# Value products of two groups at once, with 512 moving columns, in a two-layer mixer block

**Profile.** The page is one execution under the profiler, slowest core; times in us unless marked ns, Lnnn a source line. Parts: engine busy times, 40 slices in busy tenths (PEclk is TensorE's granted clock), DMA queues, the critical chain, the costliest instruction groups (busy, mean ns, idle before and its releaser), DMA issues.

```text
span 1775.2 us, 23665 instructions
## 1 busy us (share of the span) xinstructions
PE 1704.3 (96%) x9592; PEld 1254.4 (71%) x9592; DVE 909.2 (51%) x1619; ACT 599.4 (34%) x1097; POOL 72.6 (4%) x118
## 2 busy tenths in 40 slices
PE   8999999999998999999999999999999999989897
PEld 8878888888887887888887868888854444333232
DVE  6354554554567455564447767575852333323234
ACT  6433333333333432444344644574411111101012
POOL 0000000000000010101100000000002000000001
PEclk9999999999999999999999999999999999999999
DMA  8322222222231322333323123212789999999996
GB/s 312 138 77 88 80 87 75 101 83 74 105 107 48 107 95 90 116 121 114 102 90 119 49 95 143 95 72 85 286 317 410 420 420 421 420 420 421 420 421 271
DMA packets 53183, 333.46 MB, mean 188 GB/s; under 512 B 9036, under 2 KB 9212, under 8 KB 16337
## 3 DMA queue, kind: packets, MB, share of 16 engines
q1 hardware_dynamic: 44464, 305.84, 44.2%
q0 software_dynamic: 8464, 25.03, 4.2%
q10 hardware_dynamic: 144, 1.05, 0.1%
HBM read 327.37 MB, written 5.32 MB: 187 GB/s over the span
## 4 chain that ended last, share of the span: by engine, by line
PE 76%; DMA 13%; DVE 5%; ACT 3%; issue 2%; SPq 0%; ACTq 0%; DVEq 0%
PE PJ L675 17%; PE PJ L677 17%; PE PJ L676 17%; PE PJ L2917 7%; DMA m_b<-in_w_moe 6%; DMA m_a<-in_w_moe 5%; PE PJ L2948 3%; PE PB L2565 2%; DMA m_d<-in_w_moe 2%; PE PB L2969 1%; PE PB L2463 1%; PE PB L2550 1%; ACT w_hi L932 1%; PE PB L2513 1%; DVE w_lo L1471 1%
## 5 line engine op out<-in xcount | busy, mean ns | idle before, releaser
L675 PE MATMUL PJ<-hT_hi,w_hi 128*128 128x512 f32 (+1 forms) x864 | 341.8, 396 | 3.5 <-DVE x L1693 3.5
L677 PE MATMUL PJ<-hT_hi,w_lo 128*128 128x512 f32 (+1 forms) x864 | 330.5, 382 | 0.0
L676 PE MATMUL PJ<-hT_lo,w_hi 128*128 128x512 f32 (+1 forms) x864 | 329.7, 382 | 0.0
L1471 DVE TENSOR_TENSOR w_lo<-w_raw,w_hi 128x1024 fp32r<-128x1024 f32 (+1 forms) x224 | 228.1, 1032 | 152.7 <-ACT w_hi L932 151.7
L932 ACT ACTIVATE w_hi<-w_raw 128x1024 fp32r<-128x1024 f32 (+1 forms) x224 | 196.5, 900 | 27.0 <-PE PJ L677 20.6
L675 PEld LDWEIGHTS PJ<-hT_hi,w_hi 128*128 128x128 f32 x864 | 162.5, 188 | 44.7 <-issue 13.0
L677 PEld LDWEIGHTS PJ<-hT_hi,w_lo 128*128 128x128 f32 x864 | 162.4, 188 | 32.7
L676 PEld LDWEIGHTS PJ<-hT_lo,w_hi 128*128 128x128 f32 x864 | 162.8, 188 | 31.1 <-issue 2.2
L987 ACT ACTIVATE sc<-sc,stats 128x256 f32<-128x256 f32 (+2 forms) x80 | 43.4, 542 | 328.7 <-DVE stats L1554 328.7
L2165 DVE SCALAR_TENSOR_TENSOR msl<-th,PJ 128x256 f32<-128x256 f32 x32 | 13.5, 421 | 197.2 <-ACT th L1384 197.2
L675 PE MATMUL PJ<-w_hi,hT_hi 128*128 128x256 f32 x384 | 111.3, 290 | 0.0
(11 more groups left out here) (477 smaller groups left out, 2861.1 us busy)
## 6 DMA issues: line engine op xcount, KB each, us to landing
w_raw<-in_w_all SPq DMA_DIRECT2D x92, 1024.0 KB, 4.8
m_b<-in_w_moe SPq DMA_DIRECT2D x74, 1024.0 KB, 27.3
m_a<-in_w_moe SPq DMA_DIRECT2D x60, 1024.0 KB, 27.0
m_c<-in_w_moe SPq DMA_DIRECT2D x20, 1024.0 KB, 27.1
m_g<-in_w_moe SPq DMA_DIRECT2D x10, 1024.0 KB, 26.7
m_d<-in_w_moe SPq DMA_DIRECT2D x10, 1024.0 KB, 27.4
m_f<-in_w_moe SPq DMA_DIRECT2D x9, 1024.0 KB, 27.0
m_e<-in_w_moe SPq DMA_DIRECT2D x9, 1024.0 KB, 26.7
```

What stands on the lines that cost most here:

```text
L675: pe.matmul(dst, lh, rh, start=start, stop=False)
L676: pe.matmul(dst, lh, rl, start=False, stop=False)
L677: return pe.matmul(dst, ll, rh, start=False, stop=stop)
L1471: dve.tensor_tensor(w_lo[:, n % SPLIT, j * w:(j + 1) * w], w_raw[:, n % RAW, j * w:(j + 1) * w], w_hi[:, n % SPLIT, j * w:(j + 1) * w].bit ...
```

**Starting point.**

| what the profile shows | value |
|---|---|
| time of the profiled execution | 1777.11 us |
| its span | 1775.2 us |
| TensorE busy (matmuls) | 1704.3 us, 96% |
| VectorE busy | 909.2 us, 51% |
| ScalarE busy | 599.4 us, 34% |
| chain that ended last | PE 76%, DMA 13%, DVE 5%, ACT 3%, issue 2% |
| matmuls of 128x256, `PJ<-w_hi,hT_hi` (v, one of three) | x384, mean 290 ns |
| granted TensorE clock | 0.995 |

**Task.**

```python
for i in range(DEPTH):                      # 2 layers
    h = rmsnorm(x, norm_g[i])
    proj = h @ w_in[i]                      # 512x1024 by 1024x(q, k, v, q_mem, z)
    # layer 0: q, k, v each 1536 wide; layer 1: q, k each 768 wide (rotary), v 1536 wide
    main = fox_attention(q, k, v, ...) if i == 0 else retention(q, k, v)
    memo = mem_cross_attention(q_mem, mem_n, w_mem_kv[i])
    x = x + (concatenate([main, memo]) * silu(z)) @ w_out[i]
```

**Change tried.** For each pair of groups (2 and 3, 4 and 5, 6 and 7) the v weights now come together, in the even group: panel `va` holds 512 columns for the first half of the depth, panel `v` 512 columns for the second half. A `va` step starts the sum in its PSUM tile and the `v` step two steps later ends it, so each such step is two row tiles x 4 parts of the depth x 3 = 24 matmuls of 512 columns. The number of panels and of steps stays: an even group has ten steps ahead of its output panel in layer 0 and an odd one six (before eight and eight), in layer 1 eight and four (before six and six). ScalarE copies a finished tile out in two halves, one for each group; a third buffer `v3` holds the values of groups 3 and 7. Softmax slots and retention stages are put on the steps anew, the rotation of an odd group in layer 1 comes one step earlier, and in an output step with one slot VectorE adds the tile to x ahead of the gate and the splits of a finished head.

```diff
--- before.py
+++ after.py
@@ -98,9 +98,10 @@
             elif layer == 0:
                 panel("q", 2, layer=layer, g=g)
                 panel("k", 2, layer=layer, g=g)
-                panel("v", 2, layer=layer, g=g)
             else:
                 panel("rqk", 2, layer=layer, g=g)
+            if g >= 2 and g % 2 == 0:
+                panel("va", 2, layer=layer, g=g)
                 panel("v", 2, layer=layer, g=g)
             panel("z", 2, layer=layer, g=g)
             return steps[first:]
@@ -124,16 +125,16 @@
             elif g == 1:
                 attach(range(u0 + 2, u0 + 10), new)
             elif g == 7 and layer == 0:
-                attach(range(u0 + 50, u0 + 58), new)
+                attach(range(u0 + 52, u0 + 58), new)
             elif layer == 0 or g == 2:
                 attach(range(u0 + 8 * g - 6, u0 + 8 * g), new)
             if layer == 1 and g == 7:
-                retain(g, 0, new[5])
+                retain(g, 0, new[3])
             if g >= 2 and g < 7:
                 first = len(steps)
                 panel("o", 4, layer=layer, g=g - 2)
                 if layer == 0:
-                    attach(range(u0 + 8 * g, u0 + 8 * g + 2), steps[first:])
+                    attach(range(u0 + 8 * g, u0 + 8 * g + (4 if g == 6 else 2)), steps[first:])
                 elif g == 2:
                     attach(range(u0 + 16, u0 + 18), steps[first:first + 2])
                 if layer == 1:
@@ -176,7 +177,7 @@
         return g["w_out"][L][r0:r0 + 256].reshape(2, P, D)
     if kind == "o2":
         return g["w_out_2"][0][256 * pn["g"]:256 * pn["g"] + 256].reshape(2, P, D)
-    width = 256
+    width, ks = 256, range(KD)
     if kind in ("kmT", "vm"):
         w, cols = g["w_mem_kv"][pn["src"]], [256 * pn["half"] + (MEM_W if kind == "vm" else 0)]
     elif L == 2:
@@ -192,12 +193,15 @@
         elif mem:
             cols = [qm + 256 * pn["g"]]
         elif L == 0:
-            cols = [{"q": 0, "k": MAIN_W, "v": 2 * MAIN_W}[kind] + m]
-        elif kind == "v":
+            cols = [{"q": 0, "k": MAIN_W, "va": 2 * MAIN_W, "v": 2 * MAIN_W}[kind] + m]
+        elif kind in ("va", "v"):
             cols = [MAIN_W + m]
         else:
             width, cols = 128, [m // 2, MAIN_W // 2 + m // 2]
-    return [[w[k * P:(k + 1) * P, c:c + width] for c in cols] for k in range(KD)]
+        if kind in ("va", "v"):
+
+            width, ks = 512, ks[0:KD // 2] if kind == "va" else ks[KD // 2:]
+    return [[w[k * P:(k + 1) * P, c:c + width] for c in cols] for k in ks]
 
 
 def packed_panel(np, pn, g):
@@ -213,7 +217,7 @@
     count = {"act": 0, "dve": 0}
     for st in steps:
         who = "dve" if st["kind"] in ("z", "o", "o2", "gz", "ac", "ab") else "act"
-        count[who] += 1
+        count[who] += {"va": 0, "v": 2}.get(st["kind"], 1)
         st["freed"] = (who, count[who])
 
     out_steps = [s for s, st in enumerate(steps) if st["kind"] in ("o", "o2")]
@@ -247,7 +251,7 @@
 
     def rotated_at(s):
 
-        return [r for r in rope_steps if s == r + (2, 3)[steps[r]["c"]]]
+        return [r for r in rope_steps if s == r + ((2, 3), (1, 2))[steps[r]["g"] % 2][steps[r]["c"]]]
 
     def in_middle(st):
 
@@ -310,6 +314,7 @@
         x, _ = at("x", [P, NT, D], offset=top[0] - 16384 + SCRATCH)
         top[0] += 4 * NT * D
         m_g, _ = at("m_g", [P, PANEL], offset=top[0] - 4 * PANEL)
+        v3, _ = at("v3", [P, NT, 256], offset=top[0] - 6 * PANEL)
         cst, o_c = at("cst", [P, C_END])
         gbc, o_gbc = at("gbc", [P, D])
         tab0, _ = at("tab0", [P, 2, S], offset=o_gbc)
@@ -329,6 +334,10 @@
         qT, o_q = at("qT", [P, 2, 2, S])
         kT, _ = at("kT", [P, 2, 2, S])
         v, _ = at("v", [P, 2, NT, 256])
+
+        def v_of(g):
+
+            return v3 if g % 4 == 3 else v[:, g % 2]
         mT_hi, _ = at("mT_hi", [P, KD, NM], F32R, offset=o_q)
         mT_lo, _ = at("mT_lo", [P, KD, NM], F32R, offset=o_q + 4 * KD * NM)
         zs, o_z = at("zs", [P, 2, 2, S])
@@ -1024,7 +1033,7 @@
             def evacuate(s):
                 st = steps[s]
                 L, kind, c, pj = st["layer"], st["kind"], st["c"], PJ[s % 2]
-                if kind in ("o", "o2", "ac", "ab"):
+                if kind in ("o", "o2", "ac", "ab", "va"):
                     return
                 act.wait_ge(mm_done, s + 1)
                 if kind in ("cq", "ck", "cv"):
@@ -1074,8 +1083,10 @@
                 elif kind == "k":
                     act.activation(kT[:, g % 2, c, :], pj[:, 0:S], ACT.Copy).then_inc(freed_act, 1)
                 elif kind == "v":
-                    act.activation(v[:, g % 2, 2 * c:2 * c + 2, :].rearrange("p a b -> p (a b)"), pj[:, 0:S],
-                                   ACT.Copy).then_inc(freed_act, 1)
+                    for odd in range(2):
+                        act.activation(v_of(g + odd)[:, 2 * c:2 * c + 2, :],
+                                       pj.rearrange("p (a n) -> p a n", a=2)[:, :, 256 * odd:256 * odd + 256],
+                                       ACT.Copy).then_inc(freed_act, 1)
                 elif kind == "rqk":
 
                     act.activation((qT, kT)[c][:, g % 2, 1, :], pj[:, 0:S], ACT.Copy,
@@ -1629,11 +1640,17 @@
                 if stage == 5:
                     ret_scale(g, 1)
 
-            def slot_first(k, layer):
+            def slot_scores(k, layer):
                 if in_layer(k, layer):
                     soft1(k)
+
+            def slot_gate(k, layer):
                 if in_layer(k - 2, layer) and units[k - 2]["i"] == NT - 1:
                     gate(k - 2)
+
+            def slot_first(k, layer):
+                slot_scores(k, layer)
+                slot_gate(k, layer)
 
             def slot_second(k, layer):
                 if in_layer(k, layer):
@@ -1976,6 +1993,12 @@
                     for g, stage in st["rets"]:
                         ret_stage(g, stage)
                 for k in st["slots"]:
+                    if st["kind"] == "o" and not crowded:
+                        slot_scores(k, L)
+                        evacuate(s)
+                        slot_gate(k, L)
+                        slot_second(k, L)
+                        continue
                     slot_first(k, L)
                     if crowded:
                         slot_second(k, L)
@@ -2403,14 +2426,15 @@
                     for k in range(KD):
                         last = mm3(pe, pj[:, 0:256], (mT_hi[:, k, c * P:(c + 1) * P], mT_lo[:, k, c * P:(c + 1) * P]),
                                    (wh[:, k, :], wl[:, k, :]), k == 0, k == KD - 1)
-                elif kind == "v":
-                    wh, wl = w_view(n, KD)
+                elif kind in ("va", "v"):
+                    wh, wl = w_view(n, KD // 2)
+                    k0 = KD // 2 * (kind == "v")
                     for a in range(2):
                         t = 2 * c + a
-                        for k in range(KD):
-                            last = mm3(pe, pj[:, 256 * a:256 * a + 256],
-                                       (hT_hi[:, k, t * P:(t + 1) * P], hT_lo[:, k, t * P:(t + 1) * P]),
-                                       (wh[:, k, :], wl[:, k, :]), k == 0, k == KD - 1)
+                        for k in range(KD // 2):
+                            last = mm3(pe, pj[:, a * S:(a + 1) * S],
+                                       (hT_hi[:, k0 + k, t * P:(t + 1) * P], hT_lo[:, k0 + k, t * P:(t + 1) * P]),
+                                       (wh[:, k, :], wl[:, k, :]), k0 + k == 0, k0 + k == KD - 1)
                 elif kind == "o2":
                     wh, wl = w_view(n, 2)
                     k0 = 2 * (st["g"] % 2)
@@ -2491,12 +2515,13 @@
 
             def ret_states(g):
 
-                v_steps = [st["freed"][1] for st in steps if st["kind"] == "v" and st["layer"] == 1 and st["g"] == g]
+                v_steps = [st["freed"][1] for st in steps
+                           if st["kind"] == "v" and st["layer"] == 1 and st["g"] == g - g % 2]
                 pe.wait_ge(freed_act, max(v_steps))
                 pe.wait_ge(ret_act, keys_copied(g))
                 for c in range(NT - 1):
                     for h in range(2):
-                        last = pe.matmul(PS[1][ROW[h], chunk(c)], kz[:, c, h, :], v[:, g % 2, c, chunk(h)],
+                        last = pe.matmul(PS[1][ROW[h], chunk(c)], kz[:, c, h, :], v_of(g)[:, c, chunk(h)],
                                          start=True, stop=True)
                 last.then_inc(ret_pe, 1)
 
@@ -2510,7 +2535,7 @@
                 pe.wait_ge(ret_dve, states_added(g))
                 for h in range(2):
                     for c in range(NT):
-                        pe.matmul(ret_out(h)[:, chunk(c)], v[:, par, c, chunk(h)], sc[:, h, chunk(c)],
+                        pe.matmul(ret_out(h)[:, chunk(c)], v_of(g)[:, c, chunk(h)], sc[:, h, chunk(c)],
                                   start=(c == 0), stop=False)
                 for c in range(1, NT):
```

(2 more changed lines are left out.)

**Estimate beforehand.** The prediction took TensorE to be the bound through layers 0 and 1 and the weight stream in the experts' stage. It summed 1775.9 - 7.2 - 2.5 + 1.3 = 1767.5 us, 8 times in 10 between 1762.5 and 1773.

**After the run.** About level: a run takes 0.2% more time than it did.

The change makes the kernel slower: 1781.46 us median of 20 runs (1779.26 to 1784.23) against 1777.95 us of 20 runs of the kernel before (1775.22 to 1780.94). The ratio is 1.002, 95% interval [1.0014, 1.0026], so the loss of 0.2% (3.5 us) is clear of noise. The profiled execution has a span of 1780.6 us, 5.4 us over the one before.

What follows compares the result with a forecast made beforehand.

Steps and rivals of the forecast that it cites:

- the products' gain: Value steps of layers 0 and 1: 24 matmuls of 512 columns replace 48 of 256, saving about 7.2 us over 24 steps.
- the sum ahead of the gate: TensorE's waits for sums into x, 3.5 + 0.8 us behind gates and splits on VectorE: some 2.5 us should go.
- the way to the end: Experts' stage, bound by its weight stream: it starts when layer 2 frees its buffers, so earlier gains move it forward whole.
- the price of the short groups: Odd groups of layers 0 and 1, packed into fewer steps: waits like the softmax scale's 5.0 us grow 1 to 2 us.
- the start of the sum: The time of the whole kernel before the change, from which the forecast adds and subtracts its terms: 1775.9 us.
- The prediction's own way to a slower kernel: Six odd groups of layers 0 and 1: TensorE stalls some 2.5 us in each, 15 us in all, time about 1781 us.

**Why the prediction was wrong.**

**The main cause.** The change makes the odd groups short, and in the short groups VectorE's program meets results of ScalarE that aren't there yet, just ahead of output steps that need VectorE soon. In layer 1 it costs 10 us: in the step ahead of the output panel VectorE waited 3.0 us for ScalarE's root (the scale by which a head is normed), and the sum into x that frees TensorE's tile stood behind that wait. With only VectorE's order changed, so that the sum comes ahead of the scale by that root, the kernel took 1771.5 us instead of 1781.5. In layer 0 a softmax slot came to lie on the last step ahead of the output panel and the next slot right behind the first output step, so that TensorE asked for the scale 1.9 us too early, twice. With that slot moved away the kernel took 1774.9 us. With both repaired it took 1766.5 us, against 1777.8 of the kernel before.

**Right: the products' gain.** The prediction took 7.2 us (7.4 without its rounding) for 24 value steps, each of 24 matmuls 0.227 us apart in place of 48 that were 0.120 us apart. The trace has 0.228 us. From the first to the last start of a step it is 9.5 us less in the 24 steps; as this leaves out the last matmul of each, 0.228 us after and 0.120 before, 9.5 - 24 x 0.108 = 6.9 us are the gain. No run takes the products alone back; but with both repairs layer 2 began 11.3 us earlier than in the kernel before, at the same loss by the clock up to there (1.7 us), and 3.2 us less of waits leave some 8 us for the products and what else changed in TensorE's stream. By the Trainium skill (TensorE: Matmul & The Clock Gate, section "Back-to-back issue gap") the gap of an isolated matmul is N/2.4 + 2.5 ns, which would make this gain, as an estimate, 576 x 2.5 ns = 1.4 us; the same section says that in a stream with weight loads both operations set the spacing, and gives 131 ns for 512 columns there. The trace agrees with neither figure: 228 ns at 512 columns, 120 ns at 256, which is some 13 ns of fixed cost a matmul (2 x 120 - 227).

**Right: the sum ahead of the gate.** The prediction expected 2.5 us from it. All five waits behind output panels of layer 0 went (3.5 us). With this part alone taken back four of them returned and the kernel took 1787.8 us, 6.4 more.

**Right: the way to the end.** The prediction expected what is gained early to reach the end whole, as the experts' weight stream starts with what is ahead of it. In the traces layer 2 began 4.0 us later in the changed kernel, its output product too, and the span grew by 5.4 us; with both repairs layer 2 began 11.3 us earlier and the span fell by 11.6 us. So the experts' stage hides nothing of either.

**Wrong: the price of the short groups.** The step that failed is "waits like the 5.0 us for the softmax scale may grow by 1 to 2 us", put into the sum as 1.3 for all that the short groups cost. For the softmax scale itself it was near; the other waits had no term. Measured, the waits of TensorE between 140 and 1000 us grew from 17.0 to 23.9 us although 3.5 us of them had gone, so by 10.4 us: 2.2 for the softmax scale, 3.7 for the retention's masks, 3.6 for sums in layer 1, 0.9 for a rotation. To that comes a second term that the sum didn't have: TensorE's granted clock fell to half behind three of these waits, 5.1 us by the clock of the stretches (0.79, 0.79, 0.87 and 0.91 of 8 us each; a further drop, at 548 us, is in both traces). It is no chance of one trace: by the mean granted clock of every run (1 minus the clock, times the span; an estimate) the lowered clock costs 10.9 us in 20 runs of the changed kernel, 6.5 us in 14 runs of the kernel before and 5.3 us in 4 runs with both repairs. The account is then -7.2 + 6.9 + 5.1 = +4.8 us, against +4.0 at the start of layer 2 in the traces and +3.5 in the medians. Another 2.1 us of the miss lie in the start of the sum, 1775.9 us from three runs, where 20 runs gave 1777.95.

The prediction's own way to a slower kernel, stalls of 2.5 us in each of the six odd groups and 1781 us, named the mechanism and gave it a chance of 0.05. A chance this small was not earned: it rested on the slack in mean busy shares (VectorE 51%), not on VectorE's order around an output step of 2.7 us. That its 15 us come so near to the 10.4 + 5.1 us measured is in part luck: the clock was no part of it, and no new wait shows in group 7 of layer 0.

**What ScalarE's lateness is made of.** From the end of the tanh to the end of the root it is a weight split of 1.05 us, two table loads of 1.28 us and two activations of 0.69 and 0.63 us, 5 us in all. Loads and activations take as long in the kernel before, 3.9 us together. VectorE waited 5.26 us for them there, but the first output matmul came only 6 us after that wait, so TensorE lost nothing by it. The Trainium skill (ScalarE: Activation LUTs, section "What ACT_TABLE_LOAD costs") gives about 1283 ns for a load, and the trace agrees (1.28 us); it adds a drain of 1380 ns for each switch, which the trace doesn't show, as the activation starts 1.29 us after the load does.

**Open.** Why the clock falls behind one wait and not behind a like one: in the changed kernel's trace it fell after the 1.93 us of group 3 in layer 0 and not after the 1.92 us of group 5, after the 1.79 us of group 5 in layer 1 and not after the 1.79 us of group 3. It isn't the place in the program. In the trace with only layer 1's order changed the same wait of group 3 in layer 0 (1.92 us) left the clock at 1.00, and in the trace with only the softmax slots moved the same 1.79 us of group 5 in layer 1 did. So what one trace shows of the clock can't be counted on in another, and the medians and the clocks of all runs have to carry the comparison.

**What to carry to other kernels.**

A change that moves work from some steps to others should be costed at the shortened steps, by the program order of the helping engines there: which operation stands behind a wait for a third engine, and when the bound engine needs it. Mean busy shares say nothing about it. When a repacking loses time in spite of a shorter product stream, try first to put what frees the bound engine's buffers ahead of what waits: here one reordering on one engine was worth 10 us (some 4.5 of them clock, by the clocks of the runs) and turned the change into a gain.

**What was not expected of the hardware.**

A wait of TensorE of under 2 us can cost about twice its length. After 1.79 us without a matmul, in layer 1, the granted clock fell from 1.00 to half, the 1.2 GHz level, for some 3 us in the midst of back-to-back matmuls (means of 0.54 and 0.60 in two stretches of 2 us): their distance was 0.43 us instead of 0.227, and 1.7 us were lost.

```profile
838.00:840.00 2.00, 0.21 (x5) 0.05 (x1) 2.00 (x4) 0.15 (x1) 0.00 (x0) 1.00 0.00 0
840.00:842.00 2.00, 2.00 (x5) 1.60 (x6) 2.00 (x3) 0.00 (x0) 0.00 (x0) 0.54 0.69 238
842.00:844.00 2.00, 2.00 (x7) 1.54 (x6) 2.00 (x5) 0.00 (x0) 0.00 (x0) 0.60 0.72 295
844.00:846.00 2.00, 2.00 (x12) 1.64 (x11) 2.00 (x4) 0.49 (x1) 0.00 (x0) 1.00 0.00 0
```

These are stretches of 2 us of the changed kernel: busy us of PE, PEld, DVE, ACT, POOL, then granted clock, DMA share, GB/s. The drop comes with the first matmuls after the gap, not in it.

The same wait doesn't always do it. Behind the wait of 1.9 us for the softmax scale in group 3 of layer 0 this is the changed kernel, and below it the kernel with only layer 1's order changed, whose program of layer 0 is the same:

```profile
254.00:256.00 2.00, 2.00 (x6) 1.54 (x5) 1.56 (x4) 1.18 (x2) 0.00 (x0) 0.50 0.97 410
254.00:256.00 2.00, 2.00 (x10) 1.65 (x10) 1.56 (x4) 1.15 (x2) 0.00 (x0) 1.00 0.93 385
```
